# Two transformer blocks in one kernel: the 512-column and the 256-column product of a pair change places with every K tile

## The edit

With every even K tile, and not just at the start of a tile, the 512-column product comes first; with every odd one the 256-column product does. As a unit holds two K tiles, each step of a pair stage is then 512, 256, 256, 512. The flag `start` stays true for the first K tile alone. Nothing else changes: the operands, the banks, the waits and the signals are the same, and each tile still ends on the 512-column product of its last, odd K tile.

```diff
@@ product_step
-                        if cols == "pair" and start:
-                            t_.e.matmul(bank[:, :], wh, a_both, start=True, stop=False, skip_group_check=True)
+                        if cols == "pair" and kt % 2 == 0:
+                            t_.e.matmul(bank[:, :], wh, a_both, start=start, stop=False, skip_group_check=True)
                             mm = t_.e.matmul(bank[:, 0:SEQ], wl, a_hi, start=False, stop=stop, skip_group_check=True)
                         elif cols == "pair":
                             t_.e.matmul(bank[:, 0:SEQ], wl, a_hi, start=False, stop=False, skip_group_check=True)
```

## What the kernel has to compute

```python
def first_block(x, ...):
    h = jnp.concatenate([m, x], axis=1)
    h = h + hybrid_mixer(rmsnorm(h, norm_mix), w_in, b_f, conv_w, out_gain, w_out)
    h = h + swiglu(rmsnorm(h, norm_ffn), w_gate, w_up, w_down)      # D_FF 5632
    return rmsnorm(h, final_norm)[:, N_META:]

def second_block(x, ...):
    h = x @ w_in                                  # q, k, v, u and two gates
    ...
    merged = jax.nn.sigmoid(gate_attn) * y_attn + jax.nn.sigmoid(gate_pool) * y_pool
    x = layer_norm(DEEPNORM_ALPHA * x + merged @ w_out, ln_mix_g, ln_mix_b)
    f = jnp.square(jax.nn.relu(x @ w_ff1)) @ w_ff2                  # D_FF 8192
    return layer_norm(DEEPNORM_ALPHA * x + f, ln_ff_g, ln_ff_b)
```

## Where the time went without the edit

| | |
|---|---|
| median of 3 runs | 2543.99 us (2542.63 to 2544.76) |
| profiled execution, its own time | 2546.49 us |
| its span | 2544.7 us |
| granted TensorE clock, mean | 0.991 |
| TensorE products (PE), busy | 2482.7 us, 98% |
| weight loads (PEld), busy | 2229.7 us, 88% |
| VectorE, busy | 1646.2 us, 65% |
| ScalarE, busy | 1171.6 us, 46% |
| DMA, mean over the span | 177 GB/s |
| share of the PE in the chain that ended last | 92% |

### Profiler output for the unedited kernel

How to read it: one execution, slowest core, us unless ns; L and a number is a source line. 1 busy time by engine, 2 the same in 40 slices (tenths; PEclk the granted TensorE clock), 3 DMA queues, 4 the chain that set the end, 5 groups by cost and what they waited for, 6 DMA issues and landing times.

```text
span 2544.7 us, 38027 instructions
## 1 busy us (share of the span) xinstructions
PE 2482.7 (98%) x15546; PEld 2229.7 (88%) x15546; DVE 1646.2 (65%) x2557; ACT 1171.6 (46%) x1643; POOL 276.6 (11%) x303
## 2 busy tenths in 40 slices
PE   7999989999999999999999899999999999999996
PEld 7998888888888888888888788888998998999985
DVE  6545557666665666667667656577885665665776
ACT  5444444544443443545555544555543443443443
POOL 2000111100000000001221102024200110100133
PEclk9999999999999999999999999999999999999998
DMA  5654345556565655556555356665566556566552
GB/s 190 195 166 130 121 133 181 185 188 192 184 194 183 192 189 188 183 184 202 185 184 163 116 192 188 183 193 186 161 193 190 186 185 189 176 190 190 173 182 94
DMA packets 125758, 450.22 MB, mean 177 GB/s; under 512 B 13840, under 2 KB 16400, under 8 KB 125584
## 3 DMA queue, kind: packets, MB, share of 16 engines
q1 hardware_dynamic: 125584, 447.80, 55.3%
HBM read 445.65 MB, written 2.10 MB: 176 GB/s over the span
## 4 chain that ended last, share of the span: by engine, by line
PE 92%; DVE 4%; ACT 1%; POOL 1%; issue 1%; DMA 0%; SPq 0%; ACTq 0%; POOLq 0%
PE out_bank L521 43%; PE out_bank L520 22%; PE out_bank L524 7%; PE out_bank L525 7%; PE out_bank L526 7%; PE out_bank L517 3%; PE out_bank L518 2%; DVE w_lo L1082 1%; ACT w_hi L727 1%; DMA raw<-in_w_in 0%; POOL work L1712 0%; PE side_bank L596 0%; PE side_bank L634 0%; PE out_bank L543 0%; PE side_bank L595 0%
## 5 line engine op out<-in xcount | busy, mean ns | idle before, releaser
L1082 DVE TENSOR_TENSOR w_lo<-raw,w_hi 128x1024 fp32r<-128x1024 f32 x842 | 1045.2, 1247 | 625.9 <-ACT w_hi L727 624.7
L521 PE MATMUL out_bank<-a_op,w_hi 128*128 128x512 f32 x3720 | 1318.3, 395 | 0.0
L727 ACT CAST w_hi<-raw 128x1024 fp32r<-128x1024 f32 x842 | 879.3, 1050 | 939.1 <-PE out_bank L521 758.1
L520 PE MATMUL out_bank<-a_op,w_lo 128*128 128x256 f32 x3720 | 1047.3, 282 | 5.7 <-DVE w_lo L1082 5.6
L521 PEld LDWEIGHTS out_bank<-a_op,w_hi 128*128 128x128 f32 x3720 | 700.0, 188 | 150.1
L520 PEld LDWEIGHTS out_bank<-a_op,w_lo 128*128 128x128 f32 x3720 | 700.4, 188 | 18.8 <-DVE w_lo L1082 7.6
L521 PE MATMUL out_bank<-b_op,w_hi 128*128 128x512 f32 x1104 | 392.6, 396 | 0.0
L520 PE MATMUL out_bank<-b_op,w_lo 128*128 128x256 f32 x1104 | 309.2, 280 | 0.0
L525 PE MATMUL out_bank<-b_op,w_hi 128*128 128x258 f32 x1024 | 291.7, 285 | 0.0
L524 PE MATMUL out_bank<-b_op,w_hi 128*128 128x258 f32 x1024 | 290.1, 283 | 0.2 <-DVE w_lo L1082 0.2
L526 PE MATMUL out_bank<-b_op,w_lo 128*128 128x258 f32 x1024 | 287.9, 281 | 0.0
(11 more groups left out here) (248 smaller groups left out, 1932.4 us busy)
## 6 DMA issues: line engine op xcount, KB each, us to landing
raw<-in_w_ff SPq DMA_DIRECT2D x256, 512.0 KB, 4.2
raw<-in_w_in SPq DMA_DIRECT2D x224, 512.0 KB, 3.7
raw<-in_w_gu SPq DMA_DIRECT2D x176, 512.0 KB, 4.2
raw<-in_w_down SPq DMA_DIRECT2D x88, 512.0 KB, 4.2
raw<-in_w_out SPq DMA_DIRECT2D x64, 512.0 KB, 3.9
raw<-in_w_ba SPq DMA_DIRECT2D x16, 512.0 KB, 4.1
raw<-in_w_bp SPq DMA_DIRECT2D x16, 512.0 KB, 4.2
h<-in_tokens SPq DMA_DIRECT2D x8, 272.0 KB, 8.3
```

Source lines behind the costliest of these rows:

```text
L520: t_.e.matmul(bank[:, 0:SEQ], wl, a_hi, start=False, stop=False, skip_group_check=True)
L521: mm = t_.e.matmul(bank[:, :], wh, a_both, start=False, stop=stop, skip_group_check=True)
L727: a.e.copy(w_hi[:, m % SPLIT, :], raw[:, u % RAW, :]).then_inc(hi_split)
L1082: v_.e.tensor_tensor(w_lo[:, m % SPLIT, :], raw[:, u % RAW, :], w_hi[:, m % SPLIT, :].bitcast(F32), ALU.subtract).then_inc(lo_split)
```

## A guess before measuring

TensorE, busy for 98% of the span, was taken to bound the kernel, so only product spacing could change. 2,232 turned pairs at 0 to 1 ns added 0 to 2 us to 2543.99: predicted 2545 us, range 2537 to 2556.

## On the chip

Run time stayed within half a per cent, down by 0.28%.

The changed kernel takes 2536.66 us (median of 9 runs, 2535.3 to 2538.68) against 2543.81 us for the kernel before in the same runs (2542.47 to 2545.2): ratio 0.9972, 95% interval 0.9962 to 0.9982. That is 7.15 us less, or 3.2 ns for each of the 2,232 pairs that were turned (7.15 / 2,232).

The account below looks back on a forecast made before the run.

Parts of the forecast that it names:

- Nothing that is waited for gets shorter: Everywhere the change acts: TensorE busy for 98% of the span, so reordering two products shortens no wait, only alters spacing.
- The kernel before runs the new order already: First unit of a block: its four tiles run 512, 256, 256, 512 in turn, so its timeline prices the new order.
- Two turned pairs cost nothing: First unit from 1206.03 to 1208.83: 0.350 us a pair against 0.349 alternating; under 3 ns each way, the rounding.
- The term that was put at 0 to +1 ns for each turned pair: All 2,232 turned pairs: 0 to 1 ns for each unit of two pairs, together 0 to 2 us on 2543.99.
- some 5 us back: All turned pairs: a few ns less each, hidden by the rounding, would give at most this gain.
- Its own bound of 3 ns: First unit against alternating stretch: turned pairs differ by under 3 ns each way, the rounding of the timeline.
- The 15 ns more in a first unit with the b operand: From 1189.15 to 1192.01, 8 pairs took 2.86 us: up to 15 ns more, held for the block's start, not order.
- the rival that made them slower: Pairs with b moving (1,216 pairs, 608 units): 15 ns from the order, 9 us more; slower by over 0.2% given 0.25.

Follow-up runs that it names:

- the kernel with 512 columns first in every pair: Kernel before with the 512-column product ahead of the 256-column one in every pair, widths still alternating: 2545.42 us against 2544.02, ratio 1.0005.
- the opposite phase: Changed kernel's width order shifted by a K tile, turned on odd K tiles: steps of 256, 512, 512, 256; 2545.88 us against 2544.02 for the kernel before, ratio 1.0005.

## Afterwards

### Why the prediction missed

The main cause of the gain: with the products of a step (two pairs, four products) 512, 256, 256 and 512 columns wide, TensorE's stream can settle into a cycle of 693.3 ns a step, where the alternating order settles at 700. Steps read the activation from one of two buffers, a or b; the cycles below are those of steps with a. 1,087 uninterrupted steps of the changed kernel ran at 694 ns or less, 190 before; 897 steps at 6.7 ns are 6.0 of the 7.15 us. It is the order of the widths: with the widths turned and the weights left in the order low, high, low, high, the kernel took 2535.43 us against 2544.02; with the weights turned and the widths left alternating, 2544.25 against 2544.02.

*Nothing that is waited for gets shorter; only the spacing of products can change.* Right. The idle time ahead of the a products stayed at some 6 us, and the gain is all in the distances of starts.

*The kernel before runs the new order already, in the first unit (four steps) of each block of four output tiles, and shows its price.* Right, and a sound way to predict, if enough of these units are read.

*Two turned pairs cost nothing: 8 pairs in 2.80 us in a first unit, 0.350 us a pair, against 0.349 in the alternating order.* This is the step that failed. It stood on one first unit with the a operand, the first of the second block's k stage, set against an alternating stretch with the b operand, and that unit was not typical: it stands directly behind products with b. In the first block's gate and up stage the same reading gives 2.77 us for a first unit and 2.81 for the unit behind it. In 18 of the 22 blocks of that stage all four first steps took 693 or 694 ns in the kernel before, and the other 4 blocks are those directly behind products with b; over all uninterrupted first steps of the stage the median is 693 ns, over the others 700. The term that was put at 0 to +1 ns for each turned pair came out at -3.2 ns, 7.15 us less in place of 0 to 2 more. The text had allowed that a few ns, hidden by the rounding, might give some 5 us back. Its own bound of 3 ns on 2,232 turned pairs is 6.7 us, and it didn't go on to read a place where rounding hides nothing: 96 steps from one start to another fix a step to about 0.1 ns. A gain of over 0.2% had been given a chance of 0.15.

*The 15 ns more in a first unit with the b operand belong to the start of a block and not to the order.* Half right. They are not the order's: with the new order everywhere, that first unit took 2.79 us in place of 2.86, steps with the b operand fell from 702.7 to 701.3 ns on average, and the rival that made them slower, 2553 us, didn't come. (It counted 608 units, of which 112 are first units that had the new order already; 15 ns on the 496 turned ones would be 7.4 us and not 9.) But they are not the start's either, as the block still starts there. In the kernel before only 9 of the 28 blocks with b had such a first unit of 2.85 us, and in the changed kernel these nine take 2.79. The excess went when the alternating products ahead of the unit went; what makes it wasn't tested.

What the prediction couldn't have read from a first unit alone is that the gain isn't paid everywhere. 6.7 ns on all of the 1,736 turned steps with the a operand would be 11.6 us. Up to 785 steps (401 + 384) run in the other cycle of the new order, 704 and 696 ns in turn, which is 700 again: in the second block's down projection 96 steps took 67.20 us. Which cycle a stretch falls into goes with how it is entered. With one 64-column product put ahead of a group of that stage, its 96 steps took 66.56 us; with products of 32, 96 and 128 columns ahead of the other groups the short cycle didn't come. In the same profiled execution a stretch ahead of all these products, with the same instructions as in the changed kernel, ran at 700.0 ns a step in place of 693.3 for 83 steps, behind a step of 754 ns in place of 759. So the cycle of a stretch can also differ between two executions, and the effect of the 64-column product was seen once.

The order of widths alone doesn't suffice. With a step of 256, 512, 512 and 256 columns, which is the same cyclic order with the tile's end between the narrow products, the kernel took 2545.88 us against 2544.02 (ratio 1.0005, no difference), and its steps alternated between 705 and 695 ns. Letting all products of such a step read one K tile of the activation made it 2552.93 against 2543.73, so the read address has a part in the length; how address and bank share in keeping that order out of the short cycle is open. So is what in TensorE makes these cycles: their lengths were measured, their mechanism was not.

### What to carry to other kernels

Where TensorE is busy without a gap, the order of products of unequal width can still be worth a per cent of a stretch (693.3 ns against 700.0; 0.28% of the whole kernel here): read the distance between starts over a hundred products, not the mean duration of one, and in several stretches, as one stretch may sit in another cycle than the rest. If the old kernel has a few places with the new order, take all of them before you price it. A gain of this kind goes with how a stretch is entered, so an edit elsewhere may bring or lose it, and it is to be measured again after each, over several executions.

### What the runs showed that was not expected

A stream of products without waits settles into exact cycles that last for whole stages. At the full granted clock and with the a operand, 96 uninterrupted steps took 67.19 to 67.20 us in each of eleven stretches of the kernel with 512 columns first in every pair; 66.56 to 66.58 us in eight stretches of the changed kernel and 67.19 in three; and 67.50 to 67.52 with the read address held still. One and the same order of instructions has two such cycles, 693.3 and 700.0 ns a step. Two products of 256 columns in between came with a switch, and so did 5 ns in the length of one step.

The Trainium skill, in "TensorE: Matmul & The Clock Gate", section "Back-to-back issue gap", gives N / 2.4 + 2.5 ns for the isolated gap between products of N columns at full clock. As an estimate by that page, a step of 1,536 columns in four products is 650 ns in any order; this trace shows 693.3 and 700.0, 43 and 50 ns more, so here the measurement decides. The same section says that in a stream the spacing is set by the product and the weight load together. No run here tests it; weight loads were busy for 88% of the span of the kernel before.

With the opposite phase, holding the read address of the moving operand within a step made steps longer, from 700.0 to 703.3 ns.
